# Attention of a streaming encoder on one core: work units of one pair of score maps, with GpSimd multiplying the stick-breaking weights

## The chip, the cores and the metric

One NeuronCore of a Trainium2 chip runs the whole step. The time is device microseconds of one execution, the median of three runs; a profile is one more execution, recorded instruction by instruction. TensorE multiplies matrices and turns tiles (PE in the profile, its weight loads PEld), VectorE (DVE) and ScalarE (ACT) do elementwise work, GpSimd (POOL) has almost nothing to do before the change, and SyncE (SP) issues the DMAs.

## The reference

Two layers; in each, four groups of four heads attend side by side over 1024 prompt frames (in blocks of 128 queries) and 32 sample frames with 128 cached ones. The groups differ in how a score becomes a weight:

```python
z = jnp.einsum('bqhd,bkhd->bhqk', q_sb.astype(f32), k_sb) * scale
log_keep = jnp.where(strict, jax.nn.log_sigmoid(-z), 0.0)
log_between = lax.cumsum(log_keep, axis=3, reverse=True) - log_keep
a_sb = jnp.where(strict, jnp.exp(jax.nn.log_sigmoid(z) + log_between), 0.0)   # stick-breaking (sb)
...
p_df = jax.nn.softmax(jnp.where(chunk_ok, s_df, -jnp.inf), axis=-1)           # differential (df): two maps a head
o_df = jnp.einsum('bhqk,bkhd->bqhd', p_df[:, 0] - lam * p_df[:, 1], v_df)
...
p_ds = jax.nn.softmax(jnp.where(valid[:, None], s_ds, -jnp.inf), axis=-1)     # sparse (ds): top keys only
p_fx = jax.nn.softmax(jnp.where(rel <= 0, s_fx, -jnp.inf), axis=-1)           # forgetting (fx)
```

The output projection is added to the residual, and a gated feed-forward follows.

## The kernel before

Each layer runs through stages: norm, projections with the choice of the sparse keys, attention (`stage_attend`), norm, feed-forward. `stage_attend` takes the groups in the order ds, df, fx, sb. A group has nine query blocks (128 to 1024 keys in steps of 128, then the sample with 160), and each block two steps, one for a pair of heads. `AttendPlan` lists the steps, the maps of scores (two a step, four in df) and the turns of two PSUM banks (`PT`) through which everything transposed passes.

For one map TensorE multiplies queries with keys into PSUM (L1250) and adds a mask (L1260, L1270). In ds, df and fx VectorE adds the bias into an SBUF buffer of six (`prob`, L1484) and ScalarE takes the exponential (L1403); in df VectorE joins two maps (L1521 to L1524). In sb ScalarE takes two Sigmoids (L1393 into `m.soft`, L1395 into `prob`), and VectorE scans the first from the right with a running product (L1494, from `m.soft` into `m.back`) and multiplies it into the second (L1499). TensorE then transposes the map in tiles of 128 keys (L1297), an engine copies them from PSUM (L1376; ScalarE alone in df and sb, ScalarE and VectorE in turn in ds and fx), and TensorE sums the values (L1312).

The order is written out by hand in one loop for each engine. In round j TensorE does the scores of step j+1, the transposes of step j and the sums of step j-1. Between them lie pieces of the output projection of ds and df (`products`, L1119, added by VectorE at L1560), placed by `FILLED`. Maps of over 512 keys fill both banks of their half of the score PSUM, so that the next scores wait until the last ones are read (`wait_scores_read`). SyncE loads the queries of each block (L1196, a ring of three) and, in the same queue, the keys, values and biases of the next group (`load_group`, L1864 to L1872) and the rows of `w_out` (L1109).

Of the kernel before, what the change touches and what calls it, by code (L numbers as in the profile page):

```python
# [24 lines left out]
Step = namedtuple("Step", "j g e blk hp unit0 map0")  # L25
Turn = namedtuple("Turn", "i kind of a t0 tiles eng nth")
# [11 lines left out]
NH = 4  # L38
# [13 lines left out]
PROB_RING = 6  # L52
KC = D_MODEL // P
# [85 lines left out]
def place(nc):  # L139
# [58 lines left out]
    m.soft = m.bias[1][:, 0:2, :]  # L198
    m.back = m.bias[1][:, 2:4, :]
# [833 lines left out]
FILLED = dict(ds=(21, 36), df=(41, 62))  # L1033
# [3 lines left out]
class AttendPlan:  # L1037
# [3 lines left out]
    def __init__(self):  # L1041
        self.steps, unit, x = [], 0, 0
        for g in ATTEND_ORDER:
            for blk in BLOCKS:
                for hp in range(2):
                    j = len(self.steps)
                    self.steps.append(Step(j=j, g=g, e=j // 2, blk=blk, hp=hp, unit0=unit, map0=x))
                    unit += 2 if g == "df" else 1
                    x += 4 if g == "df" else 2
        self.unit_step = [s for s in self.steps for _ in range(2 if s.g == "df" else 1)]  # L1050
        self.map_step = [s for s in self.steps for _ in range(4 if s.g == "df" else 2)]
        self.turns, self.of = [], {}
        copied = {"act": 0, "dve": 0}
        for j in range(len(self.steps) + FLUSH):
            for kind, of, a, t0, tiles, eng in self.turns_at(j):
# [4 lines left out]
        self.n_exp = list(itertools.accumulate([s.g != "sb" for s in self.map_step], initial=0))  # L1060

    def step(self, j):
        return self.steps[j] if 0 <= j < len(self.steps) else None

    def ended_at(self, j, *groups):

        s = self.step(j)
        return s if s and s.hp == 1 and s.g in groups else None

    def fills_at(self, j):  # L1070

        for g, (a, b) in FILLED.items():
            if a <= j < b:
                return g, range(3 * KC * (j - a) // (b - a), 3 * KC * (j - a + 1) // (b - a))
        return None, ()

    def turns_at(self, j):
        s = self.step(j)
        for a in range(2 if s else 0):
            for t0 in range(0, len(s.blk.tiles), 4):  # L1080
                k = 2 * a + t0 // 4 if len(s.blk.tiles) > 4 else a
                eng = "act" if s.g in ("df", "sb") else ("act", "dve")[k % 2]
                yield "probs", j, a, t0, s.blk.tiles[t0:t0 + 4], eng
        if e := self.ended_at(j - 3, "df"):
            yield "squares", e.e, 0, 0, (), "act"
        if e := self.ended_at(j - 1, "ds", "df", "fx"):
            yield "recips", e.e, 0, 0, (), "act"
        g, pieces = self.fills_at(j)
# [838 lines left out]
```

## Time and profile before

| | us |
|---|---|
| median of three runs (3907.92 to 3913.81) | 3913.75 |
| the profiled execution | 3915.09 |
| its span | 3913.3 |
| attention of the first layer, 662.8 to 1096.5 | 433.7 |
| attention of the second layer, 2564.2 to 2998.0 | 433.8 |

The profile's page gives the busy time of every engine over the span; the stretches below ask for it stage by stage. A busy share says how much room there is, and the waits say who used it up. The clock in these rows is the share of TensorE's full rate (2.4 GHz) that was granted: at 0.5 it runs at 1.2 GHz and every matmul takes longer. TensorE's ends are modelled, so that a busy share of one doesn't mean that nothing can be gained.

### The profile page before, as it was taken

Reading aid. Unit: us, or ns where it says so; the run is one execution under the profiler, and the core shown is the slowest. Engines: PE = TensorE matmul, PEld = TensorE weight load, DVE = VectorE, ACT = ScalarE, POOL = GpSimd, SP = SyncE. Lnnn points to the kernel's source line nnn. Section 1 sums busy time; section 2 is a strip of 40 time slices with the busy share of each in tenths; the row PEclk is TensorE's granted clock in tenths of the full one; section 3 lists DMA queues with packets and bytes.
Section 4 is the critical chain, followed back from the end, with each engine's and each line's share of the span. In section 5 each row is a group of like instructions: output and inputs, shape, how many; then the busy total and the mean of one; then the engine's idle time right before and its main releaser. Section 6 shows DMA issues by size and latency. Waiting matters only on the chain. (4 is left out here: it accounts for less than half of the span.)

```text
span 3913.3 us, 53493 instructions
## 1 busy us (share of the span) xinstructions
PE 3586.7 (92%) x19553; PEld 2727.3 (70%) x19553; DVE 2494.6 (64%) x4584; ACT 1063.1 (27%) x2223; POOL 34.4 (1%) x160
## 2 busy tenths in 40 slices
PE   4999998989878999999969999989998799999995
PEld 2554554656558999999935555555565699999994
DVE  3288996575654666655636899936655566655655
ACT  3111122565532111111111112145544311111112
POOL 0000000000000000000000000000000000000000
PEclk7999999899999999999989999988999899999997
DMA  4111214101001111111011221131100111111101
GB/s 164 69 41 64 69 41 160 62 7 48 20 11 60 49 48 36 45 48 48 12 63 55 69 70 43 59 121 59 48 12 23 44 46 35 48 48 48 48 27 45
DMA packets 216658, 206.69 MB, mean 53 GB/s; under 512 B 23846, under 2 KB 193158, under 8 KB 214430
## 3 DMA queue, kind: packets, MB, share of 16 engines
q1 hardware_dynamic: 216478, 204.36, 16.1%
q8 instruction: 104, 1.70, 0.2%
q14 instruction: 76, 0.62, 0.1%
HBM read 159.41 MB, written 44.91 MB: 52 GB/s over the span
## 5 line engine op out<-in xcount | busy, mean ns | idle before, releaser
L1614 PE MATMUL psum<-h_split,gate_up_split 128*128 128x352 f32 x6336 | 1021.5, 322 | 44.2 <-DVE gate_up_split L1728 44.2
L1614 PEld LDWEIGHTS psum<-h_split,gate_up_split 128*128 128x128 f32 x6336 | 1013.5, 189 | 48.3 <-issue 46.9
L882 PE MATMUL psum<-arena 128*128 128x512 f32 (+4 forms) x2304 | 756.1, 486 | 0.0
L1758 DVE TENSOR_TENSOR arena<-arena,psum 128x352 f32<-128x352 f32 x1056 | 513.6, 521 | 318.0 <-PE psum L1614 318.0
L882 PEld LDWEIGHTS psum<-arena 128*128 128x128 f32 (+1 forms) x2304 | 413.0, 181 | 329.2 <-issue 290.8
L1614 PE MATMUL psum<-hid_split,down_split 128*128 128x352 f32 x3168 | 522.9, 325 | 11.1 <-DVE down_split L1728 11.1
L1614 PEld LDWEIGHTS psum<-hid_split,down_split 128*128 128x128 f32 x3168 | 516.4, 190 | 11.6 <-issue 11.6
L1021 DVE MAX8 top<-arena 128x8 f32<-128x384 f32 (+6 forms) x394 | 346.7, 880 | 13.5
L1022 DVE MATCH_REPLACE8 arena<-top,arena 128x384 f32<-128x384 f32 (+6 forms) x394 | 339.0, 861 | 0.0
L1484 DVE CUSTOM_DVE_ANT_0 arena<-psum,arena 128x128 f32<-128x128 f32 (+8 forms) x288 | 194.7, 705 | 194.4 <-PE psum L1250 88.2
L1250 PE MATMUL psum<-arena 64*128 64x512 f32 (+9 forms) x1040 | 226.7, 543 | 65.2 <-ACT arena L1395 34.0
L1699 ACT CAST hid_split<-hidden 128x1056 fp32r<-128x1056 f32 x44 | 47.3, 1076 | 834.5 <-DVE hidden L1743 834.5
L1119 PE MATMUL psum<-arena 128*128 128x352 f32 x768 | 250.8, 475 | 15.2 <-ACT arena L1443 11.7
L941 ACT COPY arena<-psum 128x768 f32<-128x768 f32 (+3 forms) x72 | 57.5, 798 | 688.9 <-PE psum L882 688.9
L1376 ACT COPY arena<-psum 128x512 f32<-128x512 f32 (+4 forms) x312 | 142.0, 478 | 364.7 <-PE psum L1297 363.1
L1403 ACT ACTIVATE arena<-arena,row_mins 128x128 f32<-128x128 f32 (+8 forms) x288 | 210.5, 734 | 7.0 <-DVE row_mins L1484 5.3
L1297 PE MATMUL psum<-const_tile,arena 128*128 128x128 f32 (+1 forms) x1216 | 196.6, 288 | 13.9 <-DVE arena L1524 6.3
L1119 PEld LDWEIGHTS psum<-arena 128*128 128x128 f32 x768 | 142.9, 194 | 92.5 <-ACT arena L1443 15.4
L1250 PEld LDWEIGHTS psum<-arena 64*128 64x128 f32 (+3 forms) x1040 | 88.6, 193 | 161.1 <-issue 104.7
L1297 PEld LDWEIGHTS psum<-const_tile,arena 128*128 128x128 f32 (+1 forms) x1216 | 134.4, 144 | 77.5 <-issue 37.2
L1312 PE MATMUL psum<-arena 128*64 128x128 f32 (+1 forms) x2432 | 182.8, 285 | 0.9 <-ACT arena L1379 0.9
L649 PE MATMUL psum<-arena 128*128 128x512 f32 (+3 forms) x576 | 161.2, 440 | 15.3 <-PEq L122 15.3
(139 smaller groups left out, 2748.2 us busy)
## 6 DMA issues: line engine op xcount, KB each, us to landing
gate_up_raw<-in_w_gate SPq DMA_DIRECT2D x44, 512.0 KB, 3.7
gate_up_raw<-in_w_up SPq DMA_DIRECT2D x44, 512.0 KB, 4.7
down_raw<-in_w_down SPq DMA_DIRECT2D x44, 512.0 KB, 3.5
arena<-in_w_in SPq DMA_DIRECT2D x24, 768.0 KB, 6.7
arena<-k_turned SPq DMA_DIRECT2D x8, 1184.0 KB, 5.7
k_turned<-arena SPq DMA_DIRECT2D x72, 128.0 KB, 2.2
q_turned<-arena SPq DMA_DIRECT2D x64, 128.0 KB, 2.1
arena<-bias_strips SPq DMA_DIRECT2D x4, 2048.0 KB, 10.2
```

The source lines that it names most:

```text
L649: ins = nc.tensor.matmul(m.ps[0:n, o + n0:o + n1], m.hT[:, c, c0:c0 + n], w[:, c, n0:n1], start=(c == 0), stop=(c == KC - 1))
L882: ins = nc.tensor.matmul(m.ps[0:n, o + n0:o + n1], m.hT[:, c, c0:c0 + n], w[:, c, n0:n1], start=(c == 0), stop=(c == KC - 1))
L1021: own(nc.vector.max(m.top[0:blk.rows, :], score))
L1022: own(nc.vector.match_replace(out=score, in_to_replace=m.top[0:blk.rows, :], in_values=score, imm_value=TAKEN))
L1119: ins = nc.tensor.matmul(out[:, 0:PIECE], m.w_out[W_OUT_SLOT[g]][:, k, c * P:(c + 1) * P], m.mix[:, MIX[g] + k, p * PIECE:(p + 1) * PIECE] ...
L1250: ins = nc.tensor.matmul(S(x0 + c)[0:n, k0:k1], m.q_ring[f, st.e % 3, st.hp, 0:n], m.kT[slot][f, st.hp, blk.key0 + k0:blk.key0 + k1], star ...
L1297: ins = nc.tensor.transpose(PT(t.i)[0:kn, i * P:i * P + n], prob(x)[0:n, k0:k0 + kn], m.ident[0:n, 0:n])
L1312: ins = nc.tensor.matmul(O(st.e)[a * HD:(a + 1) * HD, st.hp, 0:n], m.v[SLOT[st.g]][0:kn, vt, col:col + HD], m.probT[0:kn, (st.j % 2 * 2 + ...
L1403: nc.scalar.activation(p, p, ACT.Exp, bias=m.low[0:n, x % PROB_RING:x % PROB_RING + 1], scale=-1.0, accum_out=m.sums[0:n, st.e % 2, col:co ...
L1484: nc.vector.tensor_tensor_reduce(out=prob(x)[0:n, 0:blk.keys], in0=S(x)[0:n, 0:blk.keys], in1=bias, scale=1.0, scalar=3e38, op0=ALU.add, o ...
L1614: ins = nc.tensor.matmul(out, w[i], x[k], start=(first and n == 0), stop=(last and n == 2))
L1758: nc.vector.tensor_tensor(x, x, bank(m, down_bank[p])[:, 0:PIECE], ALU.add).then_inc(s.added, 1)
```

## The change

A round is now a unit: one pair of maps. In ds, fx and sb that is a step as before, in df a step is two units. In round v TensorE does the scores of unit v+2 (`AHEAD`), the transposes of unit v and the sums of unit v-1; VectorE adds the biases of v+2, scans and joins v+1; ScalarE takes the exponential of v+1 and the Sigmoids of v+2. GpSimd gets the multiplication of the sticks. `m.soft` has four buffers and the scan writes in place. The copies of sb are shared by ScalarE and VectorE as in ds and fx. The loads of the groups and of `w_out` move from SyncE's queue into ScalarE's: at the start, ahead of rounds 24, 57 and 84. `FILLED` is counted in units.

```diff
+COPIED_BY_ACT = ("df",)
-    m.soft = m.bias[1][:, 0:2, :]
-    m.back = m.bias[1][:, 2:4, :]
+    m.soft = m.bias[1]
-FILLED = dict(ds=(21, 36), df=(41, 62))
+FILLED = dict(ds=(21, 53), df=(60, 82))
+AHEAD = 2
...
-                eng = "act" if s.g in ("df", "sb") else ("act", "dve")[k % 2]
+                eng = "act" if s.g in COPIED_BY_ACT else ("act", "dve")[k % 2]
...
-            load_group("df", 1, l)(sp, s.group_in1)
-            for g in ("ds", "df"):
-                load_w_out(m, a, l, g)(sp, w_out_in[W_OUT_SLOT[g]])
-            for e in range(3, n_steps // 2):
-                if e == 14:
...
-                    load_group("fx", 0, l)(sp, s.group_in0)
...
+            for e in range(3, len(steps) // 2):
+                sp.wait_ge(s.scored, 2 * steps[2 * (e - 2)].unit0)
                 load_q(e)
...
-            for j in range(-1, n_steps + FLUSH):
-                scores(plan.step(j + 1), 0)
-                turn_probs(plan.step(j), 0)
-                weighted_sum(plan.step(j - 1), 0)
-                scores(plan.step(j + 1), 1)
-                turn_probs(plan.step(j), 1)
-                weighted_sum(plan.step(j - 1), 1)
...
+            for v in range(-AHEAD, plan.n_units + FLUSH):
+                scores(plan.unit(v + AHEAD))
+                turn_probs(plan.unit(v), 0)
+                weighted_sum(plan.unit(v - 1), 0)
+                turn_probs(plan.unit(v), 1)
+                weighted_sum(plan.unit(v - 1), 1)
...
-                if i >= 2:
-                    act.wait_ge(s.scanned, i - 1)
+                if i >= 4:
+                    act.wait_ge(s.weighed, i - 3)
...
+            def weights(v, c):
+                u = plan.unit(v + 1)
+                if u and u.st.g != "sb":
+                    exp(u, c)
+                u = plan.unit(v + AHEAD)
+                if u and u.st.g == "sb":
+                    sticks(u, c)
...
+                if v == 24:
+                    act.wait_ge(s.dve_scored, maps_before("df"))
+                    summed_before(act, "ds")
+                    load_group("fx", 0, l)(nc.scalar, s.group_in0)
...
+        @block.gpsimd
+        def _(pool):
+            for x in range(plan.first_stick, 2 * plan.n_units):
+                blk, i = units[x // 2].st.blk, x - plan.first_stick
+                pool.wait_ge(s.scanned, i + 1)
+                p = prob(x)[0:blk.rows, 0:blk.keys - 1]
+                nc.gpsimd.tensor_tensor(p, p, m.soft[0:blk.rows, i % 4, 1:blk.keys], ALU.mult).then_inc(s.weighed, 1)
...
-                keep, left = m.soft[0:n, x % 2, 0:keys], m.back[0:n, x % 2, 0:keys]
-                nc.vector.tensor_tensor_scan(out=left[:, ::-1], data0=keep[:, ::-1],
+                nc.vector.tensor_tensor_scan(out=keep[:, ::-1], data0=keep[:, ::-1],
                                              data1=m.ones[0:n, 0:1].to_broadcast([n, keys]), initial=1.0,
-                nc.vector.tensor_tensor(p, p, left[:, 1:keys], ALU.mult).then_inc(s.weighed, 1)
...
+            for v in range(-AHEAD, plan.n_units + FLUSH):
+                scan_sticks(plan.unit(v + 1), 0)
+                score(plan.unit(v + AHEAD), 0)
+                copy_probs(dve, nc.vector.tensor_copy, "dve", plan.unit(v), 0, s.kept_dve)
+                scan_sticks(plan.unit(v + 1), 1)
+                score(plan.unit(v + AHEAD), 1)
+                combine(plan.unit(v + 1))
+                copy_probs(dve, nc.vector.tensor_copy, "dve", plan.unit(v), 1, s.kept_dve)
```

VectorE in sb, where the blocks grow from 512 to 640 keys. Before, each scan (listed here as SCALAR_TENSOR_TENSOR with `ones_tile`) has its multiplication (TENSOR_TENSOR `arena<-arena`) behind it:

```order
L1499 TENSOR_TENSOR arena<-arena 128x511
L1560 TENSOR_TENSOR arena<-arena,psum 128x352
L1494 SCALAR_TENSOR_TENSOR arena<-arena,ones_tile 128x640
L1499 TENSOR_TENSOR arena<-arena 128x639
L1494 SCALAR_TENSOR_TENSOR arena<-arena,ones_tile 128x640
L1499 TENSOR_TENSOR arena<-arena 128x639
L1560 TENSOR_TENSOR arena<-arena,psum 128x352 x2
```

VectorE after the change, at the same place:

```order
L1511 SCALAR_TENSOR_TENSOR arena<-arena,ones_tile 128x640 x2
L1367 COPY arena<-psum 128x512
L1561 TENSOR_TENSOR arena<-arena,psum 128x352
L1511 SCALAR_TENSOR_TENSOR arena<-arena,ones_tile 128x640
L1367 COPY arena<-psum 128x128
L1511 SCALAR_TENSOR_TENSOR arena<-arena,ones_tile 128x640
L1367 COPY arena<-psum 128x128
```

The multiplications left VectorE, copies out of PSUM came in, and GpSimd's queue holds the 36 multiplications of a layer and nothing between them.

ScalarE where fx ends (the sample, 32x160) and sb begins (128x128), before the change. ACT_TABLE_LOAD changes the table of functions:

```order
L1403 ACTIVATE arena,row_sums<-arena,row_mins 32x160 x2
L1425 COPY arena<-psum 128x256
L1461 ACT_TABLE_LOAD
L1376 COPY arena<-psum 128x32
L1379 COPY arena<-psum 32x32
L1393 ACTIVATE arena<-psum 128x128
L1395 ACTIVATE arena<-psum 128x128
```

ScalarE after the change, at the same place:

```order
L1453 ACT_TABLE_LOAD
L1396 ACT_TABLE_LOAD
L1396 ACTIVATE arena,row_sums<-arena,row_mins 32x160
L1384 ACT_TABLE_LOAD
L1384 ACTIVATE arena<-psum 128x128
L1386 ACTIVATE arena<-psum 128x128
L1367 COPY arena<-psum 128x32
L1370 COPY arena<-psum 32x32
L1396 ACT_TABLE_LOAD
L1396 ACTIVATE arena,row_sums<-arena,row_mins 32x160
L1384 ACT_TABLE_LOAD
```

The exponentials of the last unit of fx now lie between the Sigmoids of the first unit of sb, and five table loads stand where one stood.

SyncE's queue in df before the change, where the operands of fx are loaded:

```order
L1196 DMA arena<-q_turned 128x2x128 x5
L1864 DMA arena<-k_turned 128x2368
L1866 DMA arena<-forget_sums 128x4736
L1870 DMA arena<-out_p_fox_v 128x8x256
L1871 DMA arena<-in_cache_fox_v 128x256
L1872 DMA arena<-out_s_fox_v 32x256
```

ScalarE's queue in df after the change (round 24, the block of 256 keys):

```order
L1424 ACTIVATE arena<-arena 128x256
L1866 DMA arena<-k_turned 128x2368
L1868 DMA arena<-forget_sums 128x4736
L1872 DMA arena<-out_p_fox_v 128x8x256
L1873 DMA arena<-in_cache_fox_v 128x256
L1874 DMA arena<-out_s_fox_v 32x256
L1396 ACTIVATE arena,row_sums<-arena,row_mins 128x256
L1367 COPY arena<-psum 128x256
L1396 ACTIVATE arena,row_sums<-arena,row_mins 128x256
L1432 ACTIVATE arena<-psum,const_tile 128x256
```

The five loads now stand between the copies of round 23 and the exponentials, the copy and the norm's logarithm (L1432) of round 24.

## Rows read from the trace of the kernel before

**Rows 1.** The page, part 1: busy time of each engine over the span.
```profile
PE 3586.7 (92%) x19553; PEld 2727.3 (70%) x19553; DVE 2494.6 (64%) x4584; ACT 1063.1 (27%) x2223; POOL 34.4 (1%) x160
```

**Rows 2.** Stretches: length, busy PE, PEld, DVE, ACT, POOL, granted clock, DMA share, GB/s.
```profile
664.00:750.00 86.00, 79.15 (x646) 52.61 (x648) 38.24 (x113) 42.92 (x106) 0.00 (x0) 0.91 0.27 95
750.00:895.00 145.00, 132.38 (x847) 75.39 (x844) 103.25 (x296) 85.39 (x229) 0.00 (x0) 0.89 0.12 42
895.00:988.00 93.00, 90.85 (x736) 58.77 (x735) 48.44 (x137) 45.05 (x117) 0.00 (x0) 1.00 0.16 50
988.00:1096.50 108.50, 87.61 (x676) 56.79 (x674) 75.81 (x89) 61.97 (x142) 0.00 (x0) 0.95 0.06 17
2564.20:2998.00 433.80, 389.91 (x2898) 243.37 (x2898) 265.76 (x635) 236.43 (x596) 0.00 (x0) 0.93 0.14 48
```

**Rows 3.** Waits in sb, 988 to 1096.5: us in total, times, longest.
```profile
PE psum L1250 <- ACT arena L1395: 17.0, 8, 2.6
```

**Rows 4.** Groups by line in sb: count, busy us, mean ns, idle before them.
```profile
L1494 DVE TENSOR_TENSOR_SCAN arena<-arena,ones_tile 128x128 f32<-128x128 f32 (+8 forms) x36 | 45.3, 1257 | 27.6 <-ACT arena L1395 27.5
L1499 DVE TENSOR_TENSOR arena<-arena 128x127 f32<-128x127 f32 (+8 forms) x36 | 25.5, 708 | 1.2
L1119 PE MATMUL psum<-arena 128*128 128x352 f32 x48 | 16.2, 466 | 0.0
L1461 ACT ACT_TABLE_LOAD x1 | 1.3, 1283 | 0.0
```

**Rows 5.** VectorE's scans in order of time (start, us), 512 keys to the sample.
```profile
1014.54 1.22 DVE L1494 TENSOR_TENSOR_SCAN arena<-arena,ones_tile 128x512 f32<-128x512 f32 x1 [1.19 <-ACT arena L1395]
...
1085.29 2.28 DVE L1494 TENSOR_TENSOR_SCAN arena<-arena,ones_tile 128x1024 f32<-128x1024 f32 x1
...
1088.75 0.47 DVE L1494 TENSOR_TENSOR_SCAN arena<-arena,ones_tile 32x160 f32<-32x160 f32 x1
```

**Rows 6.** GpSimd's groups by line and shape, whole span.
```profile
L1796 POOL COPY conv_tail<-arena 128x2 f32 x36 | 6.7, 187 | 0.0
...
L1796 POOL COPY conv_tail<-arena 128x2 f32<-128x2 f32 x8 | 5.9, 732 | 0.0
L675 POOL MEMSET arena<- 128x2368 f32 x2 | 4.1, 2071 | 172.9 <-POOLq L122 172.9
L981 POOL TENSOR_TENSOR forget_temps<-arena,forget_bias 128x4 f32<-128x4 f32 x16 | 3.2, 198 | 207.1 <-ACT arena L941 207.1
```

**Rows 7.** VectorE and GpSimd in the feed-forward of the first layer, order of time.
```profile
1200.48 0.83 DVE L1771 TENSOR_SCALAR arena<-arena,conv_params 128x1058 f32<-128x1058 f32 x1 [5.18 <-ACT arena L1715]
...
1200.62 0.73 POOL L1796 COPY conv_tail<-arena 128x2 f32<-128x2 f32 x1
```

**Rows 8.** SyncE's queue in order of time: loads for df, fx and sb.
```profile
664.76 0.60 SPq L1864 DMA_DIRECT2D arena<-k_turned  x1
...
673.14 0.96 SPq L1109 DMA_DIRECT2D arena<-in_w_out  x2
...
764.44 0.54 SPq L1864 DMA_DIRECT2D arena<-k_turned  x1
...
770.04 3.74 SPq L1872 DMA_DIRECT2D arena<-out_s_fox_v  x1
...
906.28 0.54 SPq L1864 DMA_DIRECT2D arena<-k_turned  x1
...
908.21 0.84 SPq L1872 DMA_DIRECT2D arena<-out_s_sb_v  x1
```

**Rows 9.** ScalarE's first exponential of the stage, order of time.
```profile
666.46 0.40 ACT L1403 ACTIVATE arena<-arena,row_mins 128x128 f32<-128x128 f32 x1 [1.62 <-DVE row_mins L1484]
```

**Rows 10.** TensorE in order of time: a wait in ds and one in df.
```profile
685.34 1.45 PE L1250 MATMUL psum<-arena 64*128 64x512 f32 x4 [4.22 <-DMA arena<-q_turned]
...
873.16 1.99 PE L1250 MATMUL psum<-arena 32*128 32x512 f32 x8 [0.61 <-DVE row_mins L1484]
```

**Rows 11.** Stretch with the df blocks of 640 to 1024 keys, columns as in rows 2.
```profile
799.00:880.00 81.00, 72.83 (x494) 42.41 (x493) 63.17 (x137) 50.52 (x111) 0.00 (x0) 1.00 0.02 6
```

More of the change, by code:

```diff
@@ L1041, in __init__ @@
     def __init__(self):
-        self.steps, unit, x = [], 0, 0
+        self.steps, self.units, x = [], [], 0
         for g in ATTEND_ORDER:
@@ L1046, in __init__ @@
                     j = len(self.steps)
[L1047 to L1051, printed above, removed]
+                    st = Step(j=j, g=g, e=j // 2, blk=blk, hp=hp, unit0=len(self.units), map0=x)
+                    self.steps.append(st)
+                    for part in range(2 if g == "df" else 1):
+                        heads = [part] if g == "df" else [0, 1]
+                        self.units.append(Unit(len(self.units), st, heads, x, part == 1 or g != "df"))
+                        x += 2
+        self.n_units = len(self.units)
         self.turns, self.of = [], {}
         copied = {"act": 0, "dve": 0}
-        for j in range(len(self.steps) + FLUSH):
-            for kind, of, a, t0, tiles, eng in self.turns_at(j):
+        for v in range(self.n_units + FLUSH):
+            for kind, of, a, t0, tiles, eng in self.turns_at(v):
                 t = Turn(len(self.turns), kind, of, a, t0, tiles, eng, copied[eng])
@@ L1059, in __init__, with unit @@
                 self.of.setdefault((kind, of, a), []).append(t)
[L1060 to L1070, printed above, removed]
+        self.first_stick = 2 * next(u.v for u in self.units if u.st.g == "sb")
+    def unit(self, v):
+        return self.units[v] if 0 <= v < self.n_units else None
@@ L1072, in fills_at, with ended_at, turns_at @@
+    def ended_at(self, v, *groups):
+        u = self.unit(v)
+        return u.st if u and u.last and u.st.hp == 1 and u.st.g in groups else None
+    def fills_at(self, v):
         for g, (a, b) in FILLED.items():
-            if a <= j < b:
-                return g, range(3 * KC * (j - a) // (b - a), 3 * KC * (j - a + 1) // (b - a))
+            if a <= v < b:
+                return g, range(3 * KC * (v - a) // (b - a), 3 * KC * (v - a + 1) // (b - a))
         return None, ()
-    def turns_at(self, j):
-        s = self.step(j)
-        for a in range(2 if s else 0):
+    def turns_at(self, v):
+        u = self.unit(v)
+        for a in (u.heads if u else ()):
+            s = u.st
@@ L1096, in last_turn_of_map @@
     def last_turn_of_map(self, x):
[L1097 to L1099 removed]
+        u = self.units[x // 2]
+        a = u.heads[0] if u.st.g == "df" else x % 2
+        return self.of["probs", u.st.j, a][-1]
 ATTEND = AttendPlan()
@@ L1144, in O, with big @@
             return bank(m, 6 + e % 2).rearrange("p (h n) -> p h n", n=P)[:, 0:2, :]
-        def big(u):
-            return plan.unit_step[u].blk.keys > BANK
+        def big(v):
+            return units[v].st.blk.keys > BANK
         def S(x):
-            st = plan.map_step[x]
-            u = st.unit0 + (x - st.map0) // 2
-            c = x % 2
-            return bank(m, 2 * c, 2) if big(u) else bank(m, 2 * c + u % 2)
+            v, c = divmod(x, 2)
+            return bank(m, 2 * c, 2) if big(v) else bank(m, 2 * c + v % 2)
         def prob(x):
```

218 lines of the change are left out of this document (97 added, 121 removed).

## The prediction

> **What bounds the kernel now.** The page's first part gives TensorE 92% of the span and GpSimd 1% [rows 1]. The change touches attention alone, two stretches of 434 us that are alike, so the next view is that of the stretches [rows 2]. TensorE is idle for 6.9 us of the 86 in ds, 12.6 of 145 in df, 2.2 of 93 in fx and 20.9 of 108.5 in sb, and the granted clock is 0.91, 0.89, 1.00 and 0.95. No order of work can win much more than this, some 43 us a layer and what the clock gives back, and most of it lies in sb. There TensorE waits longest for ScalarE's Sigmoids, 17.0 us in eight waits [rows 3]: the scores of a large block go into the banks from which ScalarE has yet to read. ScalarE in turn waits for a scan to release one of two buffers, and VectorE runs scan, multiplication, scan, multiplication, 45.3 and 25.5 us [rows 4]. In the large blocks sb is therefore a loop through three engines: from the first scan of 512 keys to the scan of the sample, ten units, it takes 1088.75 - 1014.54 = 74.2 us [rows 5].
>
> **The multiplication on GpSimd.** VectorE gives up 25.5 us a layer and takes half of the stage's copies; ScalarE gives those up. Both have room (75.8 and 62.0 busy of 108.5 [rows 2]), so the copies cost nothing. What counts is GpSimd's price and whether it can run beside the scans.
>
> Price: no row shows a long product on GpSimd. A TENSOR_TENSOR of 4 elements takes 198 ns, which I take as the fixed part, and a MEMSET writes 2368 elements in 2071 ns, 0.875 ns each [rows 6]. A product reads two streams and writes one. The bounds are one pass (reading and writing wholly at once) and three (nothing at once); I take 2.5, nearer to the upper one because a memset reads nothing. The twenty products of 511 to 1023 elements average 767: 0.198 + 767 x 0.875 = 0.87 us for one pass, 1.54 for two, 1.88 for 2.5 and 2.21 for three. The Trainium skill (GPSIMD Engine Reference, section Performance versus the Vector engine) gives 4497 ns for an addition of 2048 elements; by it, as an estimate, the average product would cost 1.7 us and the sum of this part would be some 4 us lower.
>
> Beside the scans: one row shows GpSimd working against a long VectorE instruction. A copy of two elements takes 187 ns in 36 cases, and 732 ns in the other eight [rows 6]; in those it began at 1200.62, 0.14 us into a VectorE instruction, and ended at 1201.35, when that one ended (1200.48 + 0.83) [rows 7]. So GpSimd can be shut out of SBUF by VectorE until VectorE's instruction ends. That instruction is a fast one with a single tensor to read; no row shows a scan against GpSimd. The scan reads two tensors from SBUF (`m.soft` and `m.ones`) and so does the product, and I take it that these shut each other out as well. The Trainium skill (SBUF — State Buffer, section Who interferes with whom) says so in general: a VectorE instruction with two SBUF inputs contends with a GpSimd instruction that reads SBUF, and whichever starts later is blocked until the other has ended. The trace agrees as far as the eight copies go; by this rule the stage would be as in the next sum, without it as in the second case below.
>
> Then each unit of sb costs two scans and two products one behind the other. For the ten units: 20 scans, evenly from 1.22 to 2.28 us [rows 5], 35.0; 20 products, 37.5; forty changes of hand at 0.05 (estimate), 2.0. The sum, 74.5, is +0.3 against 74.2. With two passes it is 67.8 (-6.4), with three 81.3 (+7.1). The units below 512 keys are bound by TensorE, 32 us now, and stay. The two units of lookahead take the waits for ScalarE away, and the lock comes in their place.
>
> **The loads in ScalarE's queue.** An engine that issues DMAs does nothing else. On SyncE the loads for df and `w_out` took from 664.76 to 674.10, those for fx from 764.44 to 773.78, 9.3 us each, those for sb from 906.28 to 909.05, 2.8 us [rows 8]. Behind them on ScalarE stand exponentials and copies, for which VectorE and TensorE wait. I take the same times there; the lower bound is nothing held.
> At the start the first exponential would come at 674.2 instead of 666.46 [rows 9]. TensorE has about one us of further scores to do meanwhile and loses 6.5. In return SyncE is free: the queries of the fourth block, for which TensorE waited 4.2 us [rows 10], are there in time, and the clock, 0.91 over ds [rows 2], gives back about one more (estimate). Net +1 (-5.5 to +5).
> In round 24 (df) the next unit's exponentials, the copy of the map just transposed and a product's bank (L1432) are queued behind the loads. TensorE's unit lasts 145/36 = 4.0 us on average [rows 2], less in the small blocks; about 3 us cover the wait and 6 remain (0 to 9).
> In round 57 (fx) the 2.8 us and one `w_out` load, 0.5 [rows 8], remain as 2.75. Round 84 costs 0.5 on an engine with room: nothing.
>
> **df, fx and the tables.** In the df blocks of 640 to 1024 keys TensorE idles 8.2 of 81 us at full clock [rows 11], for joins, for the norm's bank and for scores not yet read (0.61 at 873.16 [rows 10]). A unit more of lookahead takes away the first two. The third grows: `FILLED` leaves each block's last unit without a product, and that unit has no sums either, so that VectorE's two readings stand alone between two sets of scores. I take half of the idle time, with the block of 512 keys -4.5 (0 to -8.2).
> In fx 2.2 us of idle time are left to gain: -1.5. Two of the 24 products move from fx into sb (13 instead of 15 in fx by `FILLED`), each 16.2/12 = 1.35 us [rows 4]: -2.7 in fx, and hidden in sb, where TensorE has room in the blocks of 640 keys.
> Between fx and sb ScalarE now loads tables five times instead of once, 4 x 1.283 = 5.1 us [rows 4]; TensorE has some two us of sums and products in hand. +3 (0 to 5.1).
> The rest of ds, at full clock and almost without idle time, stays. GpSimd's queue holds nothing but the products.
>
> **The sum.** Each layer: +1 (start) - 4.5 + 6 (df) - 1.5 - 2.7 + 2.75 (fx) + 3 (tables) + 0.3 (sb) = +4.35; two layers +8.7. The profiled execution took 3915.09, so 3923.8; it lies 1.3 above the median of the runs, which gives **3922 us**. Its own range, from the bounds of price and waits, is 3906 to 3938.
>
> **The other ways.**
> *Scan and product overlap.* For it: the row of the lock has another kind of instruction. Then nothing stands in the way of the lookahead in sb. TensorE's own work there is 87.6 us at clock 0.95 [rows 2], 83.2 at full rate, with two products more 86; with 3 us left of waiting for the reading of scores, 89.2 instead of 108.5, -19.3. Each layer +4.35 - 0.3 - 19.3 = -15.25, together -30.5: 3883 us. Against it: two SBUF operands on both sides.
> *The lock holds, but ScalarE isn't held by the loads* (its own queue takes them at once, or the deeper order covers them). Then 6.5, 6 and 2.75 fall away: a layer -10.9, together -22: 3892 us. Against it: SyncE stood in both large loads for 9.3 us, the second time with an empty queue ahead of it [rows 8].
> *Products dearer than three passes*, as when every change of hand on GpSimd costs its 198 ns [rows 6] instead of 0.05: forty times 0.15 and three passes are +13 a layer in sb: 3915 + 2 x 17 - 1 = 3948 us. It decides from about 2.2 us for an average product. Against it: nothing, but it needs both prices at their ends.
> *The change doesn't do what it says*: the order shows that it does, so this has no chance of its own.
>
> **Chances.** Forecast 0.47, overlap 0.33, not held 0.12, dear products 0.08. A measurement of this kernel can tell about 0.2% (7.8 us) from no change: faster is below 3905.9, slower above 3921.6. The forecast's range puts 0.08 of it below, 0.37 between and 0.55 above; of the overlap and of the case of no hold some nine tenths are faster, of the dear products all slower. Faster 0.45, same 0.20, slower 0.35. The range reaches down into the overlap until 0.1 is left out, 3876, and up to 3938. Both signs are in it; the forecast alone has 3906 to 3938.
>
> **What would show it.** Lock: in the blocks of 640 keys and more, GpSimd's products and VectorE's scans never run at once, or one of them lasts as long as both, and ten units from 512 keys to the sample take 68 to 81 us. Overlap: a scan of 1024 keys keeps its 2.3 us beside a product, TensorE's share of sb goes above 95% and the stage below 95 us. Loads: ScalarE's issues of 9 us with TensorE idle behind round 24, the first exponential near 674. Tables: five loads in a row of about 9 us, and TensorE idle there. Queries: no wait near 685. I am wrong if sb changes by over 8 us a layer, if ScalarE's issues are over in 3 us, or if the granted clock in df leaves 0.89 by more than 0.05.

## The result, and the profile after

The changed kernel takes **3937.67 us** (median of four runs, 3936.91 to 3940.34) against 3912.84 (four runs of the kernel before by then): 1.0066 times as long, 95% interval 1.005 to 1.0082. The forecast was 3922, so the loss is 25 us and not 8. The profiled execution has a span of 3935.6, 22.3 more than before. The page, part 1, after (as [rows 1]):

```profile
PE 3598.1 (91%) x19553; PEld 2736.3 (70%) x19553; DVE 2496.1 (63%) x4568; ACT 1058.3 (27%) x2175; POOL 123.5 (3%) x232
```

GpSimd has its products, and VectorE is no less busy, since it took copies for them. TensorE is 11 us longer busy with as many matmuls, at a lower granted clock (0.85 instead of 0.90 in df, below). To compare stages, I cut both traces at the same events: the first issue of a query load, and ScalarE's copy that ends the last block of ds, df, fx and sb. Stretches of before by these cuts, first layer (columns as in [rows 2]):

```profile
662.83:756.54 93.71, 84.07 (x700) 56.25 (x702) 42.78 (x142) 48.53 (x131) 0.00 (x0) 0.90 0.25 89
756.54:903.26 146.72, 135.20 (x848) 76.55 (x846) 103.08 (x285) 84.51 (x227) 0.00 (x0) 0.90 0.12 42
903.26:994.25 90.99, 89.36 (x731) 57.98 (x728) 47.48 (x131) 44.81 (x116) 0.00 (x0) 1.00 0.16 50
994.25:1096.19 101.94, 81.37 (x626) 52.78 (x626) 72.40 (x78) 58.41 (x129) 0.00 (x0) 0.95 0.06 18
```

The same stretches after the change:

```profile
665.07:758.46 93.39, 79.97 (x695) 53.95 (x697) 40.98 (x133) 46.16 (x121) 0.00 (x0) 0.89 0.25 88
758.46:918.78 160.32, 141.74 (x857) 83.24 (x859) 107.01 (x300) 87.63 (x233) 0.00 (x0) 0.85 0.11 39
918.78:1017.22 98.44, 91.97 (x727) 59.07 (x727) 45.56 (x124) 50.78 (x121) 1.61 (x4) 0.97 0.15 47
1017.22:1110.22 93.00, 81.15 (x624) 50.89 (x624) 72.80 (x71) 49.09 (x96) 42.93 (x32) 0.98 0.06 18
```

The stage that the change is named after wins 8.9 us; df loses 13.6 and fx 7.4. In the second layer it is -8.9, +10.7 and +5.7. ds comes out even in both. Together the two layers lose 18.9 of the 22.3 us; 2.2 of the rest arise ahead of the first attention, which the change doesn't touch (its start lies anywhere from 662.08 to 667.56 in the profiles below). One profile tells df's length only to some 3 us: before and before_pool share their df and have it at 146.6 or 146.7 in three layers and 143.3 in the fourth; four kernels below that leave the changed df alone have 160.3 to 160.8, and this one 160.3 and 157.3. It is the granted clock that differs, or the wait behind round 24.

Where TensorE stood still (time order; the idle time before the row and what ended it stand in brackets):

```profile
676.45 1.23 PE L1240 MATMUL psum<-arena 64*128 64x128 f32 x8 [17.80 <-DMA arena<-q_turned]
...
782.37 0.95 PE L1124 MATMUL psum<-arena 128*128 128x352 f32 x1 [7.96 <-ACT arena L1367]
...
819.83 0.70 PE L1240 MATMUL psum<-arena 32*128 32x512 f32 x2 [1.12 <-DVE row_mins L1500]
...
858.40 0.76 PE L1240 MATMUL psum<-arena 32*128 32x512 f32 x2 [1.43 <-DVE row_mins L1500]
...
882.78 1.22 PE L1240 MATMUL psum<-arena 32*128 32x512 f32 x2 [1.59 <-DVE row_mins L1500]
...
930.81 0.45 PE L1287 MATMUL psum<-const_tile,arena 128*128 128x128 f32 x1 [3.00 <-ACT arena L1367]
...
1010.26 0.56 PE L1124 MATMUL psum<-arena 128*128 128x352 f32 x1 [1.63 <-ACT arena L1414]
```

Each is a place that the prediction named. The first is the start, 17.8 us where before 8.85 stood. The second is round 24, the sixth round 57, the seventh the tables. The third, fourth and fifth are the first, third and last of four waits in df, one a block: they lie in the round of a block's last unit, which has neither a product nor sums between its scores and the next (below it is called the bare unit). In round 24 ScalarE shows the cause (ACTq is the issue of a DMA):

```profile
772.62 0.36 ACTq L1866 DMA_DIRECT2D arena<-k_turned  x1
...
774.04 4.56 ACTq L1873 DMA_DIRECT2D arena<-in_cache_fox_v  x1
778.69 2.72 ACTq L1874 DMA_DIRECT2D arena<-out_s_fox_v  x1
781.46 0.51 ACT L1396 ACTIVATE arena<-arena,row_mins 128x256 f32<-128x256 f32 x1 [8.48 <-issue]
```

The five loads hold ScalarE for 8.8 us, about as long as they held SyncE [rows 8]; below, this is called the hold. TensorE waits for eight of them. The Trainium skill (DMA: Bandwidth & Descriptors, section Issuing engines are not separate DMA queues) says that issuing from several engines saves only the sequencer's time, and calls that usually small beside the DMA itself; here it is 8.8 us, and the last of the five loads has landed 15.6 us after the first issue (788.17).

In sb, the group of VectorE's longest scans, by line and shape (count, busy us, mean ns, idle before):

```profile
L1511 DVE TENSOR_TENSOR_SCAN arena<-arena,ones_tile 128x1024 f32<-128x1024 f32 x4 | 15.0, 3762 | 0.0
```

Two of GpSimd's groups in sb, same columns:

```profile
L1482 POOL TENSOR_TENSOR arena<-arena 128x1023 f32<-128x1023 f32 x4 | 8.0, 1996 | 8.9 <-DVE arena L1511 8.9
...
L1482 POOL TENSOR_TENSOR arena<-arena 128x767 f32<-128x767 f32 x4 | 6.2, 1542 | 10.4 <-DVE arena L1511 10.4
```

VectorE's scans there in order of time, the first of 512 keys and that of the sample:

```profile
1034.62 2.33 DVE L1511 TENSOR_TENSOR_SCAN arena<-arena,ones_tile 128x512 f32<-128x512 f32 x2
...
1101.58 1.91 DVE L1511 TENSOR_TENSOR_SCAN arena<-arena,ones_tile 32x160 f32<-32x160 f32 x1
```

VectorE and GpSimd in the block of 1024 keys:

```profile
1088.33 0.52 DVE L1367 COPY arena<-psum 128x384 f32<-128x384 f32 x1
1088.49 2.00 POOL L1482 TENSOR_TENSOR arena<-arena 128x1023 f32<-128x1023 f32 x1 [2.23 <-DVE arena L1511]
1088.78 3.86 DVE L1511 TENSOR_TENSOR_SCAN arena<-arena,ones_tile 128x1024 f32<-128x1024 f32 x1
```

A scan that took 2.28 us alone [rows 5] takes 3.86 beside a product: the product ends at 1090.49, and from there to the scan's end, 1092.64, are 2.15 us. The copy, which reads PSUM, isn't held up. So the lock is there. The price is two passes: 1.54 us for 767 elements, as the prediction's second bound has it.

### The profile page after: what moved, and what is told of

The parts are those of the page before. It is cut to its first block and busy times, and to the rows that moved or that the text cites. A ratio compares the mean times of both kernels' runs of the same rounds, so it can differ in the third digit from the quotient of the medians.

```text
span 3935.6 us, 53501 instructions
## 1 busy us (share of the span) xinstructions
PE 3598.1 (91%) x19553; PEld 2736.3 (70%) x19553; DVE 2496.1 (63%) x4568; ACT 1058.3 (27%) x2175; POOL 123.5 (3%) x232
## 5 line engine op out<-in xcount | busy, mean ns | idle before, releaser
L1124 PE MATMUL psum<-arena 128*128 128x352 f32 x768 | 259.9, 482 | 28.1 <-ACT arena L1367 21.3
L1124 PEld LDWEIGHTS psum<-arena 128*128 128x128 f32 x768 | 143.1, 195 | 107.7 <-ACT arena L1367 28.7
L1367 ACT COPY arena<-psum 128x512 f32<-128x512 f32 (+4 forms) x260 | 124.0, 488 | 202.1 <-PE psum L1287 201.5
```

Source lines behind the costliest of these rows:

```text
L1124: ins = nc.tensor.matmul(out[:, 0:PIECE], m.w_out[W_OUT_SLOT[g]][:, k, c * P:(c + 1) * P], m.mix[:, MIX[g] + k, p * PIECE:(p + 1) * PIECE] ...
```

## The experiments

Stage times are from the cuts above, in us, first layer / second layer (one number where only the first was cut). A ratio is to runs of the kernel before made alongside, whose medians are 3914.8 to 3915.5, and not to the 3912.8 of the first row.

| kernel | time | ratio to before, 95% | ds | df | fx | sb |
|---|---|---|---|---|---|---|
| before | 3912.8 | | 93.7 / 93.8 | 146.7 / 146.6 | 91.0 / 91.0 | 101.9 / 101.9 |
| changed | 3937.7 | 1.005 to 1.0082 | 93.4 / 93.4 | 160.3 / 157.3 | 98.4 / 96.7 | 93.0 / 93.0 |
| loads_sync | 3905.9 | 0.9967 to 0.9986 | 94.0 / 94.1 | 146.2 / 146.0 | 92.3 / 92.3 | 93.0 / 93.0 |
| tables | 3935.7 | 1.0041 to 1.0077 | 93.3 / 94.3 | 160.3 / 160.8 | 94.9 / 94.9 | 93.0 / 93.0 |
| filled | 3914.4 | 0.9987 to 1.0006 | 95.0 / 93.0 | 151.6 / 150.2 | 96.7 / 96.6 | 93.0 / 93.0 |
| phase | 3906.3 | 0.9967 to 0.9986 | 93.3 / 93.1 | 143.5 / 142.4 | 96.7 / 96.9 | 93.0 / 93.0 |
| mult_dve | 3938.2 | 1.0047 to 1.0081 | 93.3 / 93.1 | 160.4 / 160.5 | 96.7 / 96.8 | 91.6 / 91.6 |
| psum_scan | 4026.6 | 1.0264 to 1.0299 | 93.7 | 160.6 | 96.8 | 134.3 |
| before_pool | 3921.8 | 1.0009 to 1.0029 | 93.8 / 93.8 | 146.7 / 143.3 | 91.0 / 91.0 | 104.7 / 102.4 |
| combo | 3898.0 | 0.9939 to 0.9972 | 94.0 / 94.7 | 142.4 / 143.3 | 90.4 / 90.4 | 94.2 / 94.2 |
| start_later | 3942.9 | 1.0054 to 1.0094 | 93.5 / 93.4 | 160.3 / 160.3 | 96.7 / 96.8 | 93.0 / 93.0 |
| loads_phase | 3887.1 | 0.9914 to 0.9947 | 96.2 | 133.1 / 135.9 | 92.3 / 92.3 | 93.0 / 93.0 |
| best_pool | 3871.0 | 0.9871 to 0.9904 | 87.0 | 135.9 / 135.9 | 90.4 / 90.4 | 94.6 / 94.2 |
| best_dve | 3864.3 | 0.9856 to 0.9889 | 86.9 | 136.0 | 90.4 | 91.6 |

**loads_sync: the loads back in SyncE's queue.**

```diff
-            load_group("df", 1, l)(nc.scalar, s.group_in1)
...
-                    load_group("fx", 0, l)(nc.scalar, s.group_in0)
...
             for e in range(3):
                 load_q(e)
+            load_group("df", 1, l)(sp, s.group_in1)
...
+                if e == 14:
...
+                    load_group("fx", 0, l)(sp, s.group_in0)
```

> The changed kernel with every load of keys, values, biases and w_out back in SyncE's queue, at the places of the kernel before. Theory (the loads in ScalarE's queue are what costs): at the start TensorE waits about 9 us for the first queries instead of 17.8, and about 4 us for those of the fourth block come back; in df the wait of 8.0 (5.7 in the second layer) behind round 24 goes, with the half clock that follows it; in fx the wait of 3.0 goes. A layer -5 -10 -4.5, together about -38: 3899 us. Rival (the deeper order of units makes df longer, by its waits for VectorE's readings and the half clock behind them): only the waits that one sees behind the loads in rounds 24 and 57 go, -5 a layer, about 3927 us, and df stays at a clock of 0.86 or below.

32 us were won, with df -14.1 / -11.3, fx -6.1 / -4.4 and ds unchanged: nearer to the theory than to the rival. That the loads hold ScalarE, as forecast, is right, and the price is larger than the wait that one sees. But the rival has a point: the last blocks of df are no shorter (23.15 and 24.91 us for 768 and 896 keys, as after the change), and their waits for `row_mins` stand as they were (1.12, 1.27, 1.44 and 1.59). All of df in loads_sync:

```profile
758.79:904.94 146.15, 134.53 (x857) 79.68 (x859) 107.03 (x300) 87.52 (x233) 0.00 (x0) 0.91 0.13 43
```

So with the loads back in SyncE's queue the deeper order wins nothing in df: 0.6 us in either layer against before.

**tables: the exponentials ahead of the Sigmoids.**

```diff
+                u, w = plan.unit(v + 1), plan.unit(v + AHEAD)
+                if u and w and u.st.g == "fx" and w.st.g == "sb":
+                    for i in range(2):
+                        if c == 0:
+                            exp(u, i)
+                        else:
+                            sticks(w, i)
+                    return
```

> The changed kernel with ScalarE's last two exponentials of fx ahead of the first Sigmoids of sb, so that one table load stands where five stood. Theory: the 2.5 us that fx's last two blocks lost go, with TensorE's wait of 1.63 near 1010: -5 in both layers, 3932 us. Rival (sb has room and takes them back, since its lock chain sets its end): 3936 to 3938 us.

2 us, within what can't be told apart. The stage shows it better: fx -3.5 / -1.8, of which the second is the tables alone (combo against loads_sync has 1.9 in both layers) and the rest of the first a stretch at the lower clock. sb doesn't take it back.

**filled: products out of the small blocks, one in each unit of the large ones.**

```diff
-FILLED = dict(ds=(21, 53), df=(60, 82))
+FILLED = dict(ds=(30, 54), df=(60, 82))
```

> The changed kernel with FILLED of ds at (30, 54): the 24 products of ds, one in each unit of the df blocks of 512 to 1024 keys and of the sample, so that no unit there is bare; none in the blocks of 128 to 384. Theory (bare units cost: 1.1 to 1.6 us of waiting for VectorE's readings in the last unit of four blocks, and the half clock twice behind them): the four waits shrink below 0.5 us each and the clock stays at 1.0 from 807 to 909: -4 a layer, about 3930 us. Rival (the wait moves to another unit or the small blocks without products lose as much): 3935 to 3940 us.

23 us, nearly three times the theory's 8. Two things were changed at once: the bare units, and the products that stood behind the hold of round 24. So the next kernel moves only the gap.

**phase: the unit without a product is the first of a block, not the last.**

```diff
-FILLED = dict(ds=(21, 53), df=(60, 82))
+FILLED = dict(ds=(22, 54), df=(60, 82))
```

> The changed kernel with FILLED of ds at (22, 54) instead of (21, 53): as many products in every block of df, but the unit without one is the first of each block and not the last. Theory (it is the bare last unit, which has no sums either, that lets VectorE's readings stand alone and the clock fall): the waits for row_mins of 1.1 to 1.6 us shrink, the blocks of 768 and 896 keys go from 23.1 and 24.9 us to 21 and 22, the hold of round 24 stays; -5 a layer, 3927 us. Rival (what the placement of products won came from taking them out of the small blocks): 3934 to 3938 us, blocks of 768 and 896 keys as now.

**31 us from one unit's shift**, all of it in df (-16.9 / -15.0), with the loads still in ScalarE's queue and a wait of 6.79 us (7.51 in the second layer) behind round 24. TensorE's waits in df after the change (total, times, longest):

```profile
PE psum L1124 <- ACT arena L1367: 9.6, 5, 8.0
PE psum L1240 <- DVE row_mins L1500: 5.4, 4, 1.6
PE psum L1287 <- DVE arena L1526: 3.5, 6, 1.1
```

The same waits in phase:

```profile
PE psum L1124 <- ACT arena L1367: 10.1, 9, 6.8
PE psum L1287 <- DVE arena L1526: 3.0, 6, 1.1
PE psum L1287 <- DVE arena L1561: 0.2, 1, 0.2
```

The waits for `row_mins` are gone, 5.4 us. The rest is clock. All of df in phase, against 160.32 us with 141.74 busy above:

```profile
758.23:901.69 143.46, 129.91 (x857) 75.72 (x859) 106.87 (x300) 87.18 (x233) 0.00 (x0) 0.93 0.13 43
```

Of the 16.9 us, 5.0 are idle time of TensorE (18.6 and 13.6) and 11.8 are busy time of the same 857 matmuls at a higher clock. The blocks of 768 and 896 keys after the change (stretches, columns as in [rows 2]):

```profile
843.15:866.29 23.14, 21.25 (x128) 13.09 (x129) 17.65 (x37) 13.10 (x29) 0.00 (x0) 0.85 0.01 2
866.29:891.21 24.92, 22.98 (x140) 13.48 (x141) 17.05 (x34) 14.29 (x28) 0.00 (x0) 0.86 0.02 6
```

The same two blocks in phase:

```profile
834.57:853.60 19.03, 18.07 (x129) 10.81 (x131) 16.11 (x36) 13.00 (x28) 0.00 (x0) 1.00 0.02 3
853.60:874.16 20.56, 19.83 (x141) 11.67 (x142) 17.77 (x35) 14.13 (x28) 0.00 (x0) 1.00 0.03 7
```

4.1 and 4.4 us each, though the waits there were only 1.43 and 1.59: behind each of them TensorE ran at 1.2 GHz for 6.8 us. After the change, behind the waits that ended at 858.40 and 882.78:

```profile
858.91:865.74 6.83, 6.83 (x41) 4.88 (x39) 4.69 (x10) 2.10 (x4) 0.00 (x0) 0.50 0.00 0
882.81:889.63 6.82, 6.82 (x28) 3.96 (x30) 4.39 (x8) 1.91 (x5) 0.00 (x0) 0.50 0.00 0
```

Behind the wait of 1.12 (819.83) the clock was at its lower level for 3.4 us, and behind that of 1.28 (839.05) it didn't fall. So a wait of this size costs clock in some places and not in others.

**mult_dve: the multiplication back on VectorE.**

```diff
-                nc.gpsimd.tensor_tensor(p, p, m.soft[0:blk.rows, i % 4, 1:blk.keys], ALU.mult).then_inc(s.weighed, 1)
...
+                dve.wait_ge(s.scanned, i + 1)
+                nc.vector.tensor_tensor(p, p, m.soft[0:n, i % 4, 1:keys], ALU.mult).then_inc(s.weighed, 1)
```

> The changed kernel with the multiplication of sb back on VectorE, behind each scan; four buffers, copies shared and the lookahead of two units stay. Theory (scan and GpSimd's product shut each other out, so they add up anyway): ten units from the first scan of 512 keys to that of the sample take 20 scans, 35.0, 20 products at VectorE's 0.96, 19.2, and some 10 of copies and additions, 64 to 67 us against 67.0 now; time 3934 to 3940 us. Rival (GpSimd's products lie beside VectorE's work and spare it): VectorE gets 19 us more in the large blocks and the time rises to 3950 or more.

As the theory has it: the time is the same, sb is even 1.4 us shorter, and the ten units take 1097.24 - 1031.33 = 65.9 us. VectorE's groups there:

```profile
L1503 DVE TENSOR_TENSOR_SCAN arena<-arena,ones_tile 128x1024 f32<-128x1024 f32 x4 | 9.1, 2282 | 0.0
...
L1508 DVE TENSOR_TENSOR arena<-arena 128x1023 f32<-128x1023 f32 x4 | 4.9, 1225 | 0.1
```

2.28 + 1.23 = 3.51 is less than the 3.76 that a scan takes beside GpSimd. **GpSimd contributes nothing to sb's gain.**

**psum_scan: the scan reads its first tensor from PSUM.**

```diff
-                nc.scalar.activation(m.soft[0:n, i % 4, 0:keys], S(x)[0:n, 0:keys], ACT.Sigmoid, scale=-1.0)
+                nc.scalar.activation(S(x)[0:n, 0:keys], S(x)[0:n, 0:keys], ACT.Sigmoid, scale=-1.0)
-                nc.vector.tensor_tensor_scan(out=keep[:, ::-1], data0=keep[:, ::-1],
+                nc.vector.tensor_tensor_scan(out=keep[:, ::-1], data0=S(u.map0 + c)[0:n, 0:keys][:, ::-1],
```

> The changed kernel with the first Sigmoid of sb written in place over its scores in PSUM and scanned from there, so that the scan reads one tensor of SBUF (the ones) and one of PSUM; the next scores now wait for the scans. Theory (the two engines shut each other out where both read two tensors of SBUF): a scan of 1024 keys takes 2.3 us beside a product of GpSimd instead of 3.8, and the product of 511 keys 1.1 instead of 1.9; sb between 85 and 100 us a layer. Rival (any reading of SBUF by a VectorE instruction of this kind shuts GpSimd out): the scan of 1024 keys stays between 3.5 and 3.9 us.

The edit does two things beside this: the two scans of a unit now follow each other, and the scan no longer works in place. The lock is gone. VectorE's group of the longest scans in psum_scan:

```profile
L1511 DVE TENSOR_TENSOR_SCAN arena<-psum,ones_tile 128x1024 f32<-128x1024 f32 x4 | 8.9, 2272 | 0.0
```

Two scans and a product there in order of time (the first row merges both scans):

```profile
1117.68 4.46 DVE L1511 TENSOR_TENSOR_SCAN arena<-psum,ones_tile 128x1024 f32<-128x1024 f32 x2
1120.04 2.00 POOL L1480 TENSOR_TENSOR arena<-arena 128x1023 f32<-128x1023 f32 x1 [8.81 <-DVE arena L1511]
```

Two scans follow each other in 4.46 us, and GpSimd's product lies beside the second at its full pace. So it is the scan's second tensor in SBUF that shuts GpSimd out (that the scan works in place is a rival that no run takes apart). The Trainium skill (SBUF — State Buffer, section Who interferes with whom) says that a VectorE instruction with at most one input in SBUF, outside the two-port modes, doesn't contend with GpSimd, and for the scan this trace agrees. The one-tensor instruction of [rows 7] did hold GpSimd up; whether it ran in such a mode no run shows. The estimate of sb was wrong, though: 134 us instead of 85 to 100, since the scores now wait for the scans (TensorE's costliest wait in sb of psum_scan):

```profile
PE psum L1240 <- DVE arena L1511: 34.4, 9, 4.4
```

**before_pool: the kernel before with GpSimd's multiplication, its four buffers and the scan in place.**

```diff
-                nc.vector.tensor_tensor(p, p, left[:, 1:keys], ALU.mult).then_inc(s.weighed, 1)
+                    nc.gpsimd.tensor_tensor(p, p, m.soft[0:blk.rows, i % 4, 1:blk.keys], ALU.mult).then_inc(s.weighed, 1)
```

> The kernel before with one part of the change alone: the multiplication of sb on GpSimd, four buffers, scan in place. Theory (GpSimd's product only takes the place of VectorE's in a chain that stays serial, at 1.54 instead of 0.96 us for an average one; what sb won came from the lookahead of two units and four buffers): sb 98 to 106 us a layer against 101.9, time 3907 to 3922 us. Rival (GpSimd's work is the gain): sb 93, about 3897 us.

sb gets 2.7 / 0.5 us longer, the time 0.2% (0.0009 to 0.0029). TensorE still waits 15.4 us for the Sigmoids, as in [rows 3], and now 4.4 for GpSimd. So neither GpSimd nor the four buffers win by themselves. What is left for the 8.9 us in sb is the two units of lookahead and the shared copies (with mult_dve, which has both and no GpSimd, at 91.6); these two weren't taken apart.

**combo: loads, products of filled and tables mended together.**

> The changed kernel with three parts mended together: loads in SyncE's queue, FILLED of ds at (30, 54), one table load between fx and sb. Theory (their costs are apart, except for the hold of round 24, which loads and products share): loads_sync gave 3906; df loses another 4 to 5 us a layer as the waits for readings and the half clock behind them go, fx 1.8: about 3893 us. Rival (with the loads away the products' place brings nothing more): 3902 us.

The kernel is `loads_sync` with the edits of `filled` and `tables`. Its time lies between theory and rival. fx is at 90.4, and df wins 3.7 / 2.7 on loads_sync. In the blocks of 128 to 384 keys, which have no products now, the clock is low, and sb is 1.2 longer for a reason that I didn't follow. First three blocks of df in combo (stretch, columns as in [rows 2]):

```profile
760.35:795.52 35.17, 32.65 (x152) 16.97 (x153) 24.89 (x95) 21.06 (x69) 0.00 (x0) 0.61 0.43 150
```

The same blocks in loads_phase, below, which has the products of phase:

```profile
763.72:797.32 33.60, 32.15 (x177) 17.02 (x178) 26.63 (x98) 21.39 (x69) 0.00 (x0) 0.85 0.45 157
```

25 matmuls more take 1.6 us less. So the placement of phase goes into the last three kernels.

**start_later: the loads of df in ScalarE's queue ahead of round 10.**

```diff
-            load_group("df", 1, l)(nc.scalar, s.group_in1)
-            for g in ("ds", "df"):
-                load_w_out(m, a, l, g)(nc.scalar, w_out_in[W_OUT_SLOT[g]])
...
+                if v == 10:
+                    load_group("df", 1, l)(nc.scalar, s.group_in1)
+                    for g in ("ds", "df"):
+                        load_w_out(m, a, l, g)(nc.scalar, w_out_in[W_OUT_SLOT[g]])
```

> The changed kernel with the loads of df and of w_out in ScalarE's queue ahead of round 10 instead of at the start. Theory (at the start the queries share the transfer with the group's 4 MB that ScalarE issues in the same microsecond): TensorE's first wait goes from 17.8 back to 9.0 us, and a hold of 6 to 9 us appears behind round 10; ds 91 to 94 us as now. Rival (the first queries are late for another reason, such as a queue of their own that starts slowly): the first wait stays near 17.8 us and ds becomes longer by the hold.

TensorE in order of time:

```profile
667.66 0.59 PE L1240 MATMUL psum<-arena 64*128 64x128 f32 x2 [8.98 <-DMA arena<-q_turned]
...
719.21 0.45 PE L1287 MATMUL psum<-const_tile,arena 128*128 128x128 f32 x1 [5.41 <-ACT arena L1367]
```

The first wait is back at 8.98 us as soon as the 4.2 MB for df (1184, 2048 and 1024 KB) are issued later, so it was these that the queries shared the transfer with. (The two loads of `w_out` moved along; after the change they were issued 8 us behind the queries.) The hold has moved to round 10 instead, 5.4 us, and ds is as long as before.

**loads_phase, best_pool and best_dve: the parts put together.**

loads_phase is `loads_sync` with `FILLED` of `phase`. best_pool adds `tables`, and its loads for df stand behind the queries of the sixth block:

```diff
-            load_group("df", 1, l)(sp, s.group_in1)
...
             for e in range(3, len(steps) // 2):
+                if e == 6:
+                    load_group("df", 1, l)(sp, s.group_in1)
```

best_dve adds `mult_dve`.

> The changed kernel with two parts mended: FILLED of ds at (22, 54), loads back in SyncE's queue. Theory (the bare unit and the hold are apart): against phase, 3906, the hold of 6.8 us behind round 24 and its half clock go, -8, and the hold in fx, -4.4, in each layer: about 3882 us, df near 134 us. Rival (with products in every last unit, the loads' hold is what they cover, or the other way round): above 3895 us.

> The changed kernel with FILLED of ds at (22, 54), one table load between fx and sb, and the loads in SyncE's queue, those of df only behind the queries of the sixth block. Theory: 3882 as loads_phase, -1.9 a layer for the tables, -4 to -5 a layer in ds, where no query waits for the loads of df any more (5.0 us near 687): about 3870 us. Rival (ds takes the wait back elsewhere, as it did in the changed kernel): 3878 us.

> The same as best_pool with the multiplication of sb on VectorE. Theory (GpSimd brings nothing, mult_dve had sb at 91.6 instead of 93.0): -1.4 a layer against best_pool, about 3867 us. Rival (GpSimd's products spare VectorE where nothing else holds the stage up): 3 us or more above best_pool.

All three came within some 5 us of the theory. best_dve is **1.28% faster than before** (0.9856 to 0.9889). All of df in loads_phase:

```profile
763.72:896.83 133.11, 126.18 (x857) 74.37 (x858) 106.65 (x300) 87.23 (x233) 0.00 (x0) 0.96 0.14 47
```

The stretches ds, df, fx and sb in best_dve:

```profile
665.69:752.59 86.90, 82.45 (x695) 55.06 (x697) 41.06 (x133) 46.16 (x122) 0.00 (x0) 0.91 0.27 95
752.59:888.58 135.99, 129.28 (x857) 75.91 (x859) 106.74 (x300) 87.28 (x234) 0.00 (x0) 0.94 0.14 46
888.58:978.99 90.41, 88.56 (x727) 57.52 (x728) 46.66 (x128) 45.68 (x118) 0.00 (x0) 1.00 0.16 52
978.99:1070.57 91.58, 79.39 (x624) 50.03 (x624) 80.85 (x103) 49.10 (x97) 0.00 (x0) 1.00 0.06 19
```

ds wins 6.8 us against before. Of these, 4.3 are the wait for the fourth block's queries, which no longer stand behind df's 4 MB in SyncE's queue: TensorE waits 8.8 us for queries, once, where before it waited 13.1 in two waits, the first of them 8.85. The rest wasn't taken apart. And best_dve is 6.7 us faster than best_pool (2.6 to 3.0 a layer in sb): where the other costs are mended, GpSimd's multiplication is a loss.

## Why the prediction was wrong

**df is the step that failed**: -4.5 + 6 = +1.5 a layer stood there, +13.6 / +10.7 came. In the prediction's own terms: the lookahead with its bare unit, -4.5, was -0.6 in both layers (before against loads_sync), and the hold, +6, was +14.2 / +11.3 (loads_sync against the changed kernel). Both were priced by TensorE's waits alone. loads_phase, phase and loads_sync split them further (each difference is good to some 3 us, as said above):

- *The idle time that the lookahead wins back.* "I take half of the idle time", 8.2 us and no more than all of it. With the hold and the bare unit's waits out of the way (loads_phase) df is 133.1 / 135.9 against 146.7 / 146.6: -13.6 / -10.7. Of the first layer's 13.6 only 4.6 are idle time (11.5 and 6.9); 9.0 are busy time, at a granted clock of 0.96 instead of 0.90, and the prediction had left that out. Where df begins, TensorE ran at 1.2 GHz for 30.7 us before (754.29 to 785.01) and for 10.2 in loads_phase (765.85 to 776.09).
- *The bare unit.* "VectorE's two readings stand alone between two sets of scores" was written down and given some 4 us, within that half. loads_sync against loads_phase gives +13.0 / +10.1: the waits of 5.4 us, and what TensorE lost at 1.2 GHz behind them. This ate up what the lookahead won. Moving the unit makes the changed kernel 31 us faster, about as much as moving the loads (32).
- *The hold of round 24.* 6 us were forecast, with 9 as the bound. The wait is 7.96 (5.73 in the second layer), and phase against loads_phase gives +10.4 / +6.4, of which in the first layer 6.6 are idle time, as forecast, and 3.7 the clock behind it. That an issuing engine does nothing else holds for what stands behind the loads; a table load that stood ahead of them ran at 665.79, beside the issue from 665.59 to 666.04.

These sum to +9.8 / +5.8, and the two costs together make 3.8 / 4.9 more than each alone.

**sb** was forecast at +0.3 and came to -8.9, beyond the 8 us at which I wanted to be wrong. The lock holds as the prediction said, and so the case of overlap fell. The price is two passes: for these the working gave 67.8 us for the ten units, and they took 1101.58 - 1034.62 = 66.96, just below the 68 to 81 that the prediction named as the lock's sign. I had taken the nearer-to-three 2.5 "because a memset reads nothing"; a product that reads twice and writes once cost (1.542 - 0.198) / 767 = 1.75 ns an element here, two times the memset's 0.875. The estimate by the Trainium skill's figure, 1.7 us for the average product (GPSIMD Engine Reference, section Performance versus the Vector engine), was also above the 1.54 measured. The remaining 1.7 us lie outside the ten units, which the prediction let stay. It didn't ask what the lookahead would win with the multiplication left on VectorE; mult_dve answers that: a little more.

**fx and the tables** were +1.55 and came to +7.4 / +5.7. Without loads and table switches fx takes 90.4, -0.6: of the 4.2 us of gains next to nothing came. One product left the stage and not two: `FILLED` had put 14 of the 24 into fx before, not 15, so that -1.35 and not -2.7 belonged into the sum (four matmuls fewer, 731 and 727 in all, at four a product [rows 4]). The idle time stayed: 90.99 - 89.36 = 1.6 before, 90.41 - 88.56 = 1.9 in best_dve. The loads cost 6.1 / 4.4 instead of 2.75: TensorE waits 3.0 us, and the clock falls behind it. The tables cost 1.9 instead of 3; five loads of 1.28 stood there as forecast.

**ds** was +1 and came to -0.3 / -0.4, for other reasons than those given. The first exponential came at 677.66, not because ScalarE was busy with issuing (that was over by 674.3) but because the queries themselves landed 9 us later: 17.8 us of waiting. start_later shows that the group's loads did it. The wait of 4.2 us for the fourth block did go, as said, and some 5 us more were won in the last three blocks (28.7 before, 23.6 after, from one block's closing copy on ScalarE to the next), which I didn't take apart.

**The chances.** Overlap had 0.33 and is refuted, "not held" had 0.12 and is refuted by the rows of round 24, dear products had 0.08 and decided from 2.2 us, which 1.54 doesn't reach. The forecast's mechanisms were right for loads, lock and tables. The sum was wrong because the bare unit was given a few us inside another term, and because the waits were counted and the clock behind them wasn't: against before, the first layer's df has 7.1 us more of idle time and 6.5 more of busy time.

**The range.** That 3937.67 lies at the very end of 3906 to 3938 is luck. In the first layer sb came 9.2 us and ds 1.3 us better than their terms, df 12.1 and fx 5.9 worse; without sb's error the time would lie far outside. The range had no working either: the terms' own bounds, added up, reach from some -24 to +25 us a layer, and the 16 us on either side are 8 a layer.

## What to carry over

A schedule in which one unit of work is bare of filling at regular intervals cost far more here than the wait one sees (31 us for four waits of 1.1 to 1.6 us a layer): look at the granted clock behind each short wait, and put the bare unit where other work (here the sums) lies. Don't let an engine that others wait for issue large loads; give them to an idle queue, behind what is needed first. And before a product is moved to GpSimd, look at what VectorE reads meanwhile: with two SBUF tensors on both sides the two engines took turns, and the move won nothing (3937.7 with GpSimd and 3938.2 without) or lost (3871.0 and 3864.3).

## What was not expected of the hardware

- Small loads that are issued in the same microsecond as 4.2 MB from another engine land with these: the first queries (128 KB a load) took 11.4 us instead of 2.4 from their issue to TensorE's first matmul.
- Waits of 1.43 and 1.59 us were each followed by 6.8 us at 1.2 GHz in the blocks of 768 and 896 keys (0.85 and 0.86 over 23.1 and 24.9 us), and with no such wait both ran at 2.4 GHz throughout. Behind a wait of 1.28 us the clock didn't fall.
- The exclusion works in both directions: the scan of 1024 beside a product of GpSimd took 3.86 us instead of 2.28, and GpSimd's product of 511 elements, begun while a scan ran, 1.92 instead of the 1.09 of psum_scan. Copies out of PSUM weren't touched: 0.52 us for 384 columns beside a product, 0.55 in mult_dve without one.
